# Hybrid decoder trunk: gather without the root, last expert pass outside the loop, and three smaller reorderings

### Which function is being tuned?

```python
h = rmsnorm(x, norm_mix[0]); x = x + diff_attention(h, ...)       # 8 heads, w_qkv, w_o
h = rmsnorm(x, norm_ffn[0]); x = x + swiglu(h, f_gate, f_up, f_down)
h = rmsnorm(x, norm_mix[1]); x = x + rglru_block(h, ...)          # conv4, gated scan, w_out
h = rmsnorm(x, norm_ffn[1]); x = x + moe_swiglu(h, router, m_gate, m_up, m_down)
return rmsnorm(x, norm_final)

def moe_swiglu(t, router, wg, wu, wd):                            # t: 256 x 1024
    top_v, top_i = lax.top_k(t @ router, 2)                       # 2 of 8 experts
    gates = softmax(top_v)
    comb = sum(one_hot(top_i, 8) * gates[..., None], axis=1)
    return sum(comb[:, e:e+1] * ((silu(t @ wg[e]) * (t @ wu[e])) @ wd[e]) for e in range(8))
```

### What was edited?

Five edits. (1) Both token blocks at the start are scaled by VectorE; before, ScalarE took the second. (2) The second weight piece is split, and multiplied, one head at a time. (3) The third output pair of the recurrent layer is split before the last four scans; the expert loads wait for one more output pair. (4) The gather takes `x * gain`, computed by GpSimd, in place of `x * gain * root`; the root of each slot is brought in as a factor in the first pass's gate and product, and `hn` is scaled later, on ScalarE. Experts are chosen by a pairwise rank instead of two maxima, and the last projection is ordered by token block, with the router's transposes and products between its parts. (5) The last pass stands outside the loop, without the prefetch, and its down projection, scatter and additions go by halves of the columns; the stores are halved too.

```diff
@@ start, ScalarE @@
-            nc.scalar.activation(hn[:, 1, :], xres[:, 1, :], ACT.Copy, scale=rstd[:, 1:2]).then_inc(hn_b1, 1)
...
+            second_hi(0)
+            second_hi(1)
@@ start, VectorE @@
             V.tensor_scalar(hn[:, 0, :], xres[:, 0, :], rstd[:, 0:1], None, ALU.mult).then_inc(hn_ready, 1)
+            V.tensor_scalar(hn[:, 1, :], xres[:, 1, :], rstd[:, 1:2], None, ALU.mult).then_inc(hn_b1, 1)
...
+            def second_lo(m):
+                dve.wait_ge(hi_ready if m else w1_hi, 1 + m)
+                V.tensor_tensor(head_cols(w_lo[:, half_slot(1), :], m), head_cols(land(1), m),
+                                head_cols(w_hi[:, half_slot(1), :].bitcast(F32), m),
+                                ALU.subtract).then_inc(lo_ready if m else w1_lo, 1)
@@ start, TensorE @@
-            project8(1, 2)
+            pe.wait_ge(w1_lo, 1)
+            for m in range(2):
+                if m:
+                    pe.wait_ge(lo_ready, 2)
+                wh, wl = (head_cols(w[:, half_slot(1), :], m) for w in (w_hi, w_lo))
+                for c in range(KC):
+                    ins = mm3(ps[:, 2, 256 * m:256 * m + 256], xt_hi[:, c, :], xt_lo[:, c, :], wh[:, c, :], wl[:, c, :],
+                              c == 0, c == KC - 1, True)
@@ recurrent layer, VectorE and SyncE @@
-            steps(1)
+            inputs(1)
+            scans(RB // 2, RB // 2 + 1)
             y_product(2)
             lo_upto(P_OUT + 2)
+            y_low(2)
+            lo_upto(P_OUT + 3)
+            scans(RB // 2 + 1, RB)
             y_product(3)
-            y_low(2)
             y_product(4)
-            lo_upto(P_OUT + 3)
...
-            sp.wait_ge(y_ok, 3)
+            sp.wait_ge(y_ok, 4)
             with nc.sync.Fori(0, E) as p:
@@ last projection and router, TensorE @@
+            pe.wait_ge(yl_ok, RB // 2 - 1)
+            down_block(P_MOE - 2, 0, (RB - 4, RB - 3))
+            pe.wait_ge(yl_ok, RB // 2)
+            for k in range(2):
+                down_bank(P_MOE - 1, 2 + k, k, yT_hi, yT_lo, last, False)
+            down_block(P_MOE - 2, 1, (RB - 4, RB - 3))
+            pe.wait_ge(x_ready, 10)
+            transpose_block(0, range(KC), (0, 1))
+            down_bank(P_MOE - 1, 4, 2, yT_hi, yT_lo, last, False)
...
+            logits(0, range(KC))
+            pe.wait_ge(x_ready, 11)
+            transpose_block(1, range(4), (6,))
+            down_bank(P_MOE - 1, 5, 3, yT_hi, yT_lo, last, True)
...
+            logits(1, range(4))
             pe.wait_ge(x_ready, 12)
+            transpose_block(1, range(4, KC), (7, 0))
+            keep_warm(1, 2)
...
-            keep_warm(0, 8)
+            keep_warm(0, 4)
@@ router, GpSimd, ScalarE, VectorE @@
+            for k, (b, o) in enumerate(H_PARTS):
+                pool.wait_ge(x_ready, 10 + k)
+                nc.gpsimd.tensor_tensor(hn[:, b, o], xres[:, b, o], gain[:, o], ALU.mult).then_inc(xg_ok, 1)
...
+            def h_high(k):
+                b, o = H_PARTS[k]
+                act.wait_ge(xg_ok, k + 1)
+                copy(h_hi(b, o), hn[:, b, o]).then_inc(h_hi_ok, 1)
...
+            act.wait_ge(h_lo_ok, 3)
+            for b in range(NB):
+                nc.scalar.activation(hn[:, b, :], hn[:, b, :], ACT.Copy, scale=rstd[:, b:b + 1]).then_inc(hn_ready, 1)
...
-            norm(3, 1)
...
-            top(lg, m1, oh1)
-            link(V.scalar_tensor_tensor(lg, oh1, -3e38, lg, ALU.mult, ALU.add))
-            top(lg, m2, oh2)
-            link(V.tensor_tensor(sel, oh1, oh2, ALU.add))
-            V.tensor_copy(sel16[:, :, :], sel).then_inc(sel_ok, 1)
+            link(V.tensor_tensor(pair, lg.unsqueeze(2).to_broadcast([P, NB, E, E]),
+                                 lg.unsqueeze(3).to_broadcast([P, NB, E, E]), ALU.subtract))
+            link(V.tensor_tensor(above, pair, bound.unsqueeze(1).to_broadcast([P, NB, E, E]), ALU.is_gt))
+            link(V.tensor_reduce(rank, above, axis=AX_X, op=ALU.add))
+            V.tensor_scalar(sel16[:, :, :], rank, 1.5, None, ALU.is_lt).then_inc(sel_ok, 1)
...
+            dve.wait_ge(sroot_ps, 1)
+            V.tensor_copy(slot_root, ps[:, D0 + 1, 0:1]).then_inc(sroot_ok, 1)
@@ last pass, TensorE @@
+                if final:
+                    down_e(2, 2, COUNT[2])
+                    pe.wait_ge(el_ok, p * EC + 4)
+                    for q, half in ((0, 0), (1, 0), (2, 0), (0, 1), (3, 0), (1, 1)):
+                        down_last(q, half)
+                    scatter(0)
+                    down_last(2, 1)
+                    down_last(3, 1)
+                    return
...
-            with T.Fori(1, total) as p:
+            with T.Fori(1, last) as p:
                 expert(p)
+            expert(last, True)
+            keep_warm(TB + 1, 5)
+            scatter(1)
```

More of the change, by code:

```diff
@@ L266, in build_trunk, with h_hi, h_lo @@
         rt_b = [work[:, 2048 + 16 * k:2064 + 16 * k].rearrange("p (b e) -> p b e", b=NB) for k in range(12)]
-        h_hi = split[:, 0:2048].rearrange("p (b n) -> p b n", b=NB)
-        h_lo = split[:, 2048:4096].rearrange("p (b n) -> p b n", b=NB)
+        H_PARTS = ((0, slice(0, 1024)), (1, slice(0, 512)), (1, slice(512, 1024)))
+        def h_hi(b, o):
+            at = (0 if b == 0 else 1024 if o.start < 512 else 4608) + o.start
+            return split[:, at:at + o.stop - o.start]
+        def h_lo(b, o):
+            at = (2560 if b == 0 else 3584 if o.start < 512 else 5120) + o.start
+            return split[:, at:at + o.stop - o.start]
         y_hi = split[:, 4096:5120]
@@ L276, in build_trunk @@
         fetched = work[:, 8704:9728]
+        row_squares = work[:, 8704:9728]
+        pair = work[:, 2240:2368].rearrange("p (b e f) -> p b e f", b=NB, e=E)
+        above = work[:, 2368:2496].rearrange("p (b e f) -> p b e f", b=NB, e=E)
+        bound = work[:, 2496:2560].rearrange("p (e f) -> p e f", e=E)
+        slot_root = small[:, 388:389]
         squares = work[:, 0:2048].rearrange("p (b n) -> p b n", b=NB)
@@ L283, in land, with head_cols @@
             return x_ring[:, s, :] if s < XR else w_ring[:, s - XR, :]
+        def head_cols(w, m):
+            return w.rearrange("p (c n) -> p c n", c=KC)[:, :, P * m:P * m + P]
         sel16 = sb("sel16", [P, NB, E], BF16)
@@ L334, in build_trunk @@
         hn_b1 = sem("hn_b1")
+        w1_hi, w1_lo = sem("w1_hi"), sem("w1_lo")
+        sroot_ps, sroot_ok = sem("sroot_ps"), sem("sroot_ok")
         root_ps, gate_raw, ixs_ok = sem("root_ps"), sem("gate_raw"), sem("ixs_ok")
@@ L384, in _ @@
             sp.dma_start(xres[:, :, :], x_rows[0:S, :].rearrange("(b p) n -> p b n", p=P)).then_inc(x_back, 16)
-            sp.wait_ge(hn_ready, 5)
-            sp.dma_start(out[0, P:S, :], hn[:, 1, :]).then_inc(out_done, 16)
-            sp.wait_ge(out_done, 16 * NB)
+            for half in range(2):
+                o = slice(512 * half, 512 * half + 512)
+                sp.wait_ge(hn_ready, 4 + half)
+                sp.dma_start(out[0, P:S, o], hn[:, 1, o]).then_inc(out_done, 16)
+            sp.wait_ge(out_done, 16 * 2 * NB)
         @block.gpsimd
@@ L471, in _ @@
             pool.wait_ge(route_ok, 1)
-            total = nc.gpsimd.value_load(passes.bitcast(I32), min_val=E, max_val=E + XP)
-            with nc.gpsimd.Fori(1, total) as p:
+            pool.wait_ge(last_ok, 1)
+            last = nc.gpsimd.value_load(last_pass.bitcast(I32), min_val=E - 1, max_val=E + XP - 1)
+            with nc.gpsimd.Fori(1, last) as p:
                 add_back(p)
                 fetch(p)
-            pool.wait_ge(sc_ok, 2)
+            add_back(last)
             pool.wait_ge(in_gain, 32)
-            nc.gpsimd.tensor_tensor(hn[:, 0, :], xres[:, 0, :], gain[:, :], ALU.mult).then_inc(xg_ok, 1)
+            for half in range(2):
+                o = slice(512 * half, 512 * half + 512)
+                pool.wait_ge(sc_ok, 1 + 2 * half)
+                nc.gpsimd.tensor_tensor(hn[:, 0, o], xres[:, 0, o], gain[:, o], ALU.mult).then_inc(xg_ok, 1)
         @block.scalar
@@ L737, in _, with expert @@
             square_sum(3, 0)
-            square_sum(3, 1)
+            def h_high(k):
+                b, o = H_PARTS[k]
+                act.wait_ge(xg_ok, k + 1)
+                copy(h_hi(b, o), hn[:, b, o]).then_inc(h_hi_ok, 1)
+            h_high(0)
             act.wait_ge(xt_ps, 30)
             copy(xtf[:, 0:4, P:S], ps[:, 6, :].rearrange("p (c t) -> p c t", c=4)).then_inc(xtf_a, 1)
+            h_high(1)
+            act.wait_ge(xt_ps, 31)
+            copy(xtf[:, 4:6, P:S], ps[:, 7, 0:256].rearrange("p (c t) -> p c t", c=2)).then_inc(xtf_a, 1)
+            h_high(2)
+            square_sum(3, 1)
+            hi_upto(P_MOE + 1)
             root(3)
[L742 to L745, removed]
+            for j, b in enumerate((M0, M1)):
+                act.wait_ge(gat_ps, j + 1)
+                copy(xt_hi[:, 4 * j:4 * j + 4, 0:P], ps[:, b, :].rearrange("p (c t) -> p c t", c=4)).then_inc(gat_hi, 1)
+            hi_upto(P_MOE + 2)
```

(166 more changed lines are left out.)

156 lines of the change are left out of this document (92 added, 64 removed).

### What did one profiled run look like?

How to read it: one execution, slowest core, us unless ns; L and a number is a source line. 1 busy time by engine, 2 the same in 40 slices (tenths; PEclk the granted TensorE clock), 3 DMA queues, 4 the chain that set the end, 5 groups by cost and what they waited for, 6 DMA issues and landing times.

```text
span 1394.5 us, 18322 instructions
## 1 busy us (share of the span) xinstructions
PE 1376.8 (99%) x6810; PEld 1160.9 (83%) x6810; DVE 1125.6 (81%) x969; ACT 932.5 (67%) x736; POOL 65.2 (5%) x76
## 2 busy tenths in 40 slices
PE   8999999999999999999999999999999999999997
PEld 8988888899978878888888888888888888888885
DVE  5676554469977989898888989889898898988886
ACT  6656443355856767777777777777777686777765
POOL 4000000001200000000000000000000000000000
PEclk9999999999998999999999999999999999999999
DMA  9534655743487999999999999999999999999992
GB/s 317 174 131 172 213 194 196 233 152 102 171 332 245 376 382 365 387 404 354 383 387 361 370 389 411 333 394 395 357 374 389 410 337 387 399 351 379 391 374 88
DMA packets 147117, 437.84 MB, mean 314 GB/s; under 512 B 7225, under 2 KB 30386, under 8 KB 147074
## 3 DMA queue, kind: packets, MB, share of 16 engines
q1 hardware_dynamic: 143120, 424.44, 81.1%
q0 software_dynamic: 3744, 12.28, 3.0%
q10 hardware_dynamic: 210, 0.54, 0.1%
HBM read 429.35 MB, written 7.88 MB: 314 GB/s over the span
## 4 chain that ended last, share of the span: by engine, by line
PE 94%; DVE 4%; ACT 1%; DMA 0%; issue 0%; SPq 0%; DVEq 0%; ACTq 0%
PE ps L1435 88%; PE ps L1845 2%; DVE w_lo L1311 1%; PE ps L1717 1%; ACT w_hi L487 1%; PE ps L1890 1%; DVE w_lo L853 0%; DMA w_ring<-in_attn_w_qkv_dram 0%; PE ps L1775 0%; PE ps L1520 0%; PE ps L1642 0%; PE ps L1491 0%; PE ps L1793 0%; ACT xt_hi L520 0%; PE ps L1529 0%
## 5 line engine op out<-in xcount | busy, mean ns | idle before, releaser
L487 ACT ACTIVATE w_hi<-w_ring 128x2048 fp32r<-128x2048 f32 (+1 forms) x257 | 487.6, 1909 | 177.1 <-PE ps L1435 167.6
L1311 DVE TENSOR_TENSOR w_lo<-w_ring,w_hi 128x2048 fp32r<-128x2048 f32 x191 | 434.0, 2287 | 71.1 <-ACT w_hi L487 70.8
L1435 PE MATMUL ps<-w_hi,xt_hi 128*128 128x512 f32 (+1 forms) x1152 | 450.8, 391 | 0.7 <-DVE w_lo L1311 0.7
L1435 PE MATMUL ps<-w_lo,xt_hi 128*128 128x512 f32 (+1 forms) x1152 | 446.2, 387 | 0.0
L1435 PE MATMUL ps<-w_hi,xt_lo 128*128 128x512 f32 (+1 forms) x1152 | 446.0, 387 | 0.0
L1435 PE MATMUL ps<-w_hi,split 128*128 128x512 f32 x1152 | 356.9, 391 | 1.5 <-DVE split L1168 0.7
L487 ACT ACTIVATE w_hi<-work 128x2048 fp32r<-128x2048 f32 x144 | 275.3, 1917 | 114.2 <-PE ps L1435 114.2
L1311 DVE TENSOR_TENSOR w_lo<-work,w_hi 128x2048 fp32r<-128x2048 f32 x141 | 320.8, 2287 | 35.1 <-ACT w_hi L487 34.3
L1435 PEld LDWEIGHTS ps<-w_hi,split 128*128 128x128 f32 x1152 | 214.6, 188 | 48.8 <-issue 3.6
L1435 PEld LDWEIGHTS ps<-w_hi,xt_hi 128*128 128x128 f32 x1152 | 217.2, 189 | 44.4 <-DVE w_lo L1311 1.5
L1435 PEld LDWEIGHTS ps<-w_lo,xt_hi 128*128 128x128 f32 x1152 | 216.9, 188 | 44.6
(11 more groups left out here) (272 smaller groups left out, 698.3 us busy)
## 6 DMA issues: line engine op xcount, KB each, us to landing
w_ring<-in_moe_w_up_dram SPq DMA_DIRECT2D x72, 1024.0 KB, 8.3
w_ring<-in_moe_w_down_dram SPq DMA_DIRECT2D x72, 1024.0 KB, 6.1
work<-in_moe_w_gate_dram SPq DMA_DIRECT2D x64, 1024.0 KB, 7.6
w_ring<-in_moe_w_gate_dram SPq DMA_DIRECT2D x48, 1024.0 KB, 7.3
work<-in_moe_w_up_dram SPq DMA_DIRECT2D x40, 1024.0 KB, 7.8
work<-in_moe_w_down_dram SPq DMA_DIRECT2D x40, 1024.0 KB, 6.3
w_ring<-in_attn_w_qkv_dram SPq DMA_DIRECT2D x11, 1024.0 KB, 10.7
w_ring<-in_ffn_w_gate_dram SPq DMA_DIRECT2D x11, 1024.0 KB, 5.1
```

What stands on the lines that cost most here:

```text
L487: return nc.scalar.activation(out, in_, ACT.Copy)
L1311: V.tensor_tensor(w_lo[:, half_slot(n), :], land(n), w_hi[:, half_slot(n), :].bitcast(F32), ALU.subtract).then_inc(lo_ready, 1)
L1435: ins = T.matmul(acc, stationary, moving, start=start and k == 0, stop=stop and k == 2)
```

### What were the times without the change?

| what | value |
|---|---|
| median of 3 runs | 1395.63 us (1391.80 to 1395.69) |
| profiled execution, its own time | 1396.34 us |
| profiled execution, span | 1394.5 us |
| PE busy | 1376.8 us (99%) |
| DVE busy | 1125.6 us (81%) |
| ACT busy | 932.5 us (67%) |
| POOL busy | 65.2 us (5%) |
| share of the chain that ended last | PE 94%, DVE 4%, ACT 1% |
| DMA mean | 314 GB/s |

### What did the forecast say?

TensorE was taken to bound the kernel almost everywhere, leaving gains only where it waits or runs at a lower clock. 1.0 + 0.4 + 4.5 + 0.9 + 1.3 = 8.1 us gave 1387.5 us, 8 times in 10 between 1382 and 1393.

### Faster or slower?

About level: a run takes 0.19% less time than it did.

The changed kernel takes 1391.55 us (median of 20 runs, 1389.84 to 1393.48) against 1394.80 us before (20 runs). The medians differ by 3.25 us, where 8.1 us were forecast; the ratio is 0.9981, with a 95% interval of 0.9972 to 0.9990, so the change is faster by about 0.2%. Runs of one and the same kernel fall into two groups, some microseconds apart, and the slower group shows a lower mean granted clock of TensorE, so medians mix two cases. Before, with the 29 further runs taken beside the experiments, 18 of 49 runs lie at 1390.97 to 1392.38 us and 31 at 1394.31 to 1396.95 us. The clock is on record for those 29: 0.995 or 0.996 in the nine faster ones, 0.991 to 0.995 in the others. Changed, the 11 runs with a mean clock of 0.997 or 0.998 lie at 1389.84 to 1391.58 us, and the 9 with 0.993 to 0.995 at 1391.99 to 1393.48 us.

A forecast was written before the change was run, and what follows sets the result against it.

The forecast's parts named there:

- stated bounds: Whole kernel: the time was to lie between 1382 and 1393 us, 8 times in 10.
- the case that was given a chance of 0.12: Whole kernel: changed time within 0.3% of the time before, chance 0.12.
- router term: Router to first expert: gather 3.5 us earlier, expert entry about 6 us earlier; 4.5 us survive, set by VectorE.
- the 4.9 us forecast: Last mixer projection and router: 0.4 us for the output pair plus 4.5 us for the router.
- Start: Kernel start: splitting the second weight piece by head and scaling both token blocks on VectorE return waits, 1.0 us.
- Output pair ahead of the scans: Last mixer projection: the 0.66 us wait for a low part goes; later expert loads leave 0.4 us.
- strongest risk: First expert: later loads hold VectorE's split ahead of residual additions, stalling TensorE about 4 us; part of the 1399 us case.
- Last pass and tail: Last pass: prefetch transposes fall away, 0.9 us. Tail: halved additions and stores, one half's scatter in the matmul stream, 1.3 us.
- The few microseconds of instruction loading: Unrolled last pass: instruction loading costs a few microseconds; part of the opposing case of about 1399 us.

### Why was the prediction wrong?

The direction was right and the time lies inside the stated bounds, but the size was not right: 8.1 us were forecast, 3.25 us measured, which is about 0.2% and so the case that was given a chance of 0.12. The step that failed is the router term, 4.5 us for gathering earlier and entering the first expert earlier. The main cause is that the forecast read the clock of one execution as that of all, and took for granted that the change lifts it. In the traced execution of the old kernel TensorE's granted clock is at 1.2 GHz for about 13 us of the router stage and the first expert. The forecast counted on a gather 3.5 us earlier and an entry 6 us earlier, so some 2.5 us had to come from a shorter gather, which has as many matmuls as before: from the higher clock. But of the old kernel's 49 runs 18 lie 4.5 us lower (medians 1391.41 and 1395.95 us), with a higher mean clock where it is on record (no trace shows one of them), and had much less to win; and of the changed kernel's 20 runs 9 still lose the clock (1392.71 against 1390.07 us). These are the slower and the faster group of each kernel.

The traces show it. From the traced old execution (clock down) to the traced changed one (clock up), TensorE enters the first expert 6.0 us earlier, and 4.5 us of lead beyond the start's are left at the same transposes later in the first pass (476.73 - 470.76 = 6.0 us, less 1.4), close to the 4.9 us forecast for the output pair and the router. That agreement is luck of the pair. In a trace of the changed kernel with only its last pass and tail put back, at the lower clock like the old one, the gather takes 7.06 us, the entry is 2.6 us earlier than in the old one, and the lead at those transposes is 3.3 us, of which 1.5 are the start's. Between the groups of runs, the whole change gains 1.3 us (faster groups) or 3.2 us (slower groups); the faster groups are not alike in clock to the last digit (0.995 or 0.996 before, 0.997 or 0.998 after). With nothing but more keep-warm matmuls the old kernel lost its runs near 1396 us, and 12 runs had a median of 1392.11 us against 1395.73 us beside them.

Point by point:

- **Start, forecast 1.0 us.** About right: 1.4 us between the two traces (150.94 - 149.51 = 1.43 us at the head of the first feed-forward layer), and it stays so to the recurrent layer. The wait for the second piece's low part is gone. All traces with the old start reach that point at 150.45 to 151.08 us and those with the new one at 149.43 to 149.58 us, so the gain is 0.9 to 1.7 us.
- **Output pair ahead of the scans, forecast 0.4 us.** Wrong in its waits. The 0.66 us wait is gone, but two came: 0.34 us for the low part of the projection's last weight piece, which ScalarE splits behind the last two output pairs, and 0.60 us because VectorE's split of the later-loaded first expert piece stands ahead of the residual additions. The second is the stall that the prediction named as its strongest risk, and priced at 4 us. No run undid this edit alone, so its net stays open.
- **Router, forecast 4.5 us.** This term was mis-sized, as said above: the selection did come 3.4 us earlier, but with the clock alike this term and the output pair together gave 1 to 2 us at the lower clock. With the clock up there is a second miss. The prediction let VectorE alone set what survives, and left out ScalarE: the scaling of `hn`, taken off VectorE, is 2.17 us of ScalarE ahead of the first silu, and TensorE waited 1.79 us for that silu. With the scalings moved behind later pieces the faster group of runs came to 1388.61 us, 1.46 us less. A wait of 0.72 us for VectorE came in its place, so VectorE is the next to bound this stage. The Trainium skill, "ScalarE: Activation LUTs", under "What ACT_TABLE_LOAD costs", puts a table load at about 1283 ns; the trace agrees, with 1.28 us for the one between these scalings and the silu. The same section adds about 1380 ns of drain to each switch; here no such gap shows, as the load starts 0.02 us after the split ahead of it ends and the silu 0.01 us after the load.
- **Last pass and tail, forecast 0.9 + 1.3 us.** Mis-sized: with the last pass back in the loop and the old tail the kernel was slower by only 0.9 us in either group. The prefetch transposes are gone, and the stretch from the last matmul of the down projection to the end is shorter (13.1 us before, 11.1 us after). But going by halves uses up weight pieces twice as fast: TensorE waits 0.55 us for the third piece's low part, then 0.35 us for the first scatter's operand, and the scatter itself takes 1.2 us of the stream. With another order of the half pieces the time from the last pass's fourth up projection to the end was 0.5 us shorter. The few microseconds of instruction loading that the prediction named as a risk of the unrolled last pass don't show: in the changed kernel's trace TensorE is busy without a gap from 1240 to 1340 us, where that pass begins and runs.

Taken together by the medians of the faster groups: 1.3 us in all, less 1.4 for the start and 0.9 for the tail, leaves the middle (output pair and router) about 1 us slower than before; in the slower groups it is about 0.9 us faster (1.8 us by the two traces at the lower clock). What makes the clock fall in one run and not in the next stays open. More keep-warm matmuls made its loss rarer (4 of 12 runs) and cheaper, but did not prevent it.

### What carries over to other kernels?

Before a stage is priced from one trace, look at the granted clock in it and at the spread of the runs: where runs form two groups, price the change in each, and don't count a higher clock as the change's own gain unless a run shows that the change brings it. When work is moved off a busy engine, follow the engine that gets it up to its next hand-over to TensorE; 2 us of ScalarE ahead of one silu cost 1.5 us of time, more than the whole change won between its faster runs and those of the old kernel. When a product is reordered by halves of its columns, each weight piece lasts half as long, and the engine that prepares the pieces must be that far ahead.

### What did the runs show of the hardware?

The clock's level is not a property of the program alone: runs of one kernel on one chip form groups 4.5 us apart. In both traces of the old kernel the granted clock falls at about 411 us, after 3.2 us of router products that are 8 columns wide, is up again from about 415 us, while TensorE waits about 1 us for the selection, and falls once more at about 418 us, for 10 us. Keep-warm matmuls between the products, in a variant of that kernel, did not stop the fall at about 411 us in the traced run, but TensorE was at 2.4 GHz again from 418 us on. In two traces of the changed kernel's variants (last pass and tail put back; scalings moved) the clock is at 1.2 GHz in one stretch, from 411 or 412 to 424 or 426 us; in the changed kernel's own trace it doesn't fall in this stage.

A VectorE subtraction took longer where GpSimd multiplied beside it. In the changed kernel VectorE's 128x1024 subtraction took 1.90 us there; one of the same shape at the start took 1.22 us, and two of 128x512 with GpSimd idle took 1.29 us together. The traces of its variants show the same (1.89 or 1.90 us in each):

```profile
9.71 1.22 DVE L1025 TENSOR_TENSOR w_lo<-w_ring,w_hi 128x1024 fp32r<-128x1024 f32 x1
...
404.88 1.27 POOL L472 TENSOR_TENSOR hn<-xres,gain 128x512 f32<-128x512 f32 x1 [0.81 <-DVE xres L1013]
...
405.33 1.90 DVE L1288 TENSOR_TENSOR split<-hn,split 128x1024 fp32r<-128x1024 f32 x1 [0.53 <-ACT split L517]
...
413.31 1.29 DVE L1288 TENSOR_TENSOR split<-hn,split 128x512 fp32r<-128x512 f32 x2
```

The Trainium skill, "GPSIMD Engine Reference", section "Specifications", says that GpSimd shares its SBUF interfaces with VectorE, with contention where a VectorE instruction has two SBUF inputs; this subtraction has two, and the trace agrees.
